# A transformer layer step on one core: another sequence between attention and experts, and another way to choose the experts

## Chip, core and metric

The kernel runs on one core of one Trainium2 chip. Its engines are PE (TensorE), DVE (VectorE), ACT (ScalarE), POOL (GpSimd) and SP (SyncE, which here only issues transfers); sixteen DMA engines move the data. The metric is the device time of one execution in microseconds, lower is better. All data are 32-bit floats.

## What is computed

One layer of a model with two kinds of tokens: a prompt of 512 tokens and 8 samples with one new token each, whose 4096 past keys and values lie in pages of a cache.

```python
x = x + ga1 * _merge_heads(attn, conv_y, gate_b, g_attn_out, g_conv_out, w_out)
h = _rms_norm(x, g_norm2) * (1.0 + sc2) + sh2
x = x + ga2 * _hier_moe(h, w_rg, b_rg, w_re, b_re, w_eg, w_eu, w_ed)
```

`_hier_moe` is the choice and the experts. A token has 4 group values and 32 expert values (8 for each group):

```python
gprob = jax.nn.softmax(glog, axis=-1)
g_oh = jax.nn.one_hot(jnp.argmax(glog, axis=-1), N_GROUPS)
gp = jnp.sum(gprob * g_oh, axis=-1, keepdims=True)
elog_sel = jnp.einsum('ng,nge->ne', g_oh, elog)
topv, topi = lax.top_k(jax.nn.softmax(elog_sel, axis=-1), TOP_K)   # TOP_K = 2
topv = topv / jnp.sum(topv, axis=-1, keepdims=True) * gp
```

An expert is silu(x wg) * (x wu), times wd, with x of 1024 and a hidden width of 256. There are 32 experts, 3 MB of weights each. At the end there is a last norm with its own scale `g_final` and shift. The kernel also writes keys, values, log forget values and convolution rows.

## The kernel before

The rows are five tiles: four of 128 prompt tokens and one with the 8 samples (`LATE` puts it last, as number 4). Each engine has its own list of work, written out by hand; engines wait for each other by counters (semaphores). On one engine nothing overtakes: what stands behind a wait waits too. On DVE, `step(...)` around an operation makes DVE wait for its end before the next one; operations without it follow each other freely.

The end of the attention still takes blocks of cached values: `values(n)` does n blocks of products, and `gather_values(b)` collects sample b's heads once ACT has copied them (`own_heads(b)`). A value block frees a buffer of a ring of seven, into which POOL fetches another. Between them stand:

* `out_tile(t, after)` and `out_part(t, half, k0)`: output product of tile t, in banks 4 and 5 (t even) or 6 and 7. After part number n of eight, a value block follows where n is in `after`.
* DVE `residual(i)`: adds this product to x. ACT `second_norm(i)`: sum of squares and root. DVE `second_norm(i)`: scale and shift, into one of two row buffers.
* ACT `rows_out(i)`: stores these rows to DRAM (`h_scratch`), from which the experts' rows are gathered later. PE `turn_rows(i)`, ACT `rows_turned(i)`: the rows transposed. PE `route(i)` and DVE `logits(i)`: 36 router values per token.
* The samples' attention output on the side: PE `sample_sums`, `sample_head_squares`, `out_samples_conv`, `out_samples`, with small steps on DVE and ACT; the last tile needs it.

Then comes the choice, for all five tiles at once, on DVE (`choose`, lines 1819 to 1868): greatest group, its eight expert values, two exponentials on ACT (`choice_exp`), first and second expert by `first_of`, weights, and `both_sum`, the running count of tokens for each expert. PE's `ranks` turns these into a place within the expert, DVE's `ranks` and `slots` compare it with 64 slots, and PE's `tables` gives for each expert the rows to gather, the rows to scatter and the weights. DVE's `read_tables` writes them, and POOL gathers the rows of expert after expert (L2190). Ahead of the ranks PE has eight products left that spread the last six modulation vectors over the partitions (`spread_narrow`, `spread_wide`), with copies on ACT; `last_scale` on DVE multiplies `g_final` into one of them.

Experts: five places for weights (`exp_w`), 3 MB each. SP's queue (L2341 for gate and up, L2345 for down) fills places 0 and 1 when the last value block is used, places 2 and 3 when the output weights have been used (`wo_part_done` 2), and place 4 in two parts; its down weights wait for `mod_scaled` 6, the end of `last_scale`, because `g_final` lay in the same memory. Expert e + 5 can be loaded when PE has used the weights of expert e (`gu_done`, `y_done`). PE's `turn_in`, `front_of` (gate and up), `turn_back` and `back_of` (down) follow each other expert by expert, with the products' evacuation on ACT and DVE; POOL scatters the results.

## Time and profile before

| | us |
|---|---|
| median of 3 runs | 898.41 |
| lowest, highest | 895.85, 902.39 |
| span of the profiled execution | 898.3 |
| PE busy | 764.2 (85%) |
| DVE busy | 532.6 (59%) |
| POOL busy | 260.4 (29%) |
| ACT busy | 171.3 (19%) |
| read from HBM | 304.42 MB, written 14.98 MB, together 356 GB/s over the span |

Shares of busy time are means over stages that have different limits: up to about 545 us the cache is read and the attention is done, from there to about 608 us the stage between attention and experts runs, and then the 32 experts. What an edit of the middle stage is worth is read from its own rows, and from what holds the experts up.

### The profile page before, as it was taken

The page shows a single profiled execution, that of the slowest core. Times are in us where ns is not written, and L with a number is a line of the kernel's source. Part 1 is how long each engine was busy: PE and PEld are TensorE (multiplying, and loading weights), DVE is VectorE, ACT ScalarE, POOL GpSimd, SP SyncE. Part 2 cuts the span into 40 slices and gives each one's busy share as a digit, 9 for nine tenths or more (in the row PEclk, how much of TensorE's full clock was granted, in tenths as well). Part 3 has the DMA queues.
Part 4 walks back from the last instruction along what each step waited for, and adds up shares of the span by engine and source line. Part 5 has one row for each costly group of instructions (what it writes and reads, how often), then busy time and mean ns, then how long its engine had stood idle before and what let it go on. Part 6 is the DMA issues. An engine that isn't in the chain of part 4 may idle for free.

```text
span 898.3 us, 9756 instructions
## 1 busy us (share of the span) xinstructions
PE 764.2 (85%) x3872; PEld 361.6 (40%) x3872; DVE 532.6 (59%) x659; ACT 171.3 (19%) x359; POOL 260.4 (29%) x271
## 2 busy tenths in 40 slices
PE   4979999789999999998997897858999888879720
PEld 1623333234444443334432434335555555545400
DVE  3196896878489997598799812561333222222238
ACT  3200211021131233132301210322111111111002
POOL 2462124334244342222355400002232212212100
PEclk9889999999999995585599798658999999999975
DMA  8999599998988999999989937655999999999733
GB/s 347 396 409 406 208 352 362 416 417 339 369 306 293 385 376 419 386 399 419 370 307 416 421 122 302 258 214 196 410 408 410 411 409 411 410 410 406 282 151 155
DMA packets 67140, 311.80 MB, mean 347 GB/s; under 512 B 12195, under 2 KB 12687, under 8 KB 42006
## 3 DMA queue, kind: packets, MB, share of 16 engines
q1 hardware_dynamic: 39994, 161.11, 45.6%
q0 software_dynamic: 24496, 145.65, 41.1%
q10 hardware_dynamic: 2604, 4.40, 1.3%
q8 instruction: 31, 0.51, 0.2%
q14 instruction: 15, 0.12, 0.0%
HBM read 304.42 MB, written 14.98 MB: 356 GB/s over the span
## 4 chain that ended last, share of the span: by engine, by line
PE 42%; DMA 25%; DVE 22%; issue 5%; SPq 3%; ACT 2%; POOL 1%; ACTq 0%; POOLq 0%; DVEq 0%
PE bank L556 8%; DVE R_kv L1512 6%; PE bank L974 6%; DMA R_kv<-in_w_expert_up_dram 5%; DVE R_sc L1514 5%; PE bank L521 4%; DMA R_kv<-in_cache_v_dram,kv_index 4%; PE bank L811 3%; PE bank L998 3%; DMA R_w<-in_w_expert_up_dram 3%; DMA R_q<-in_w_expert_up_dram 3%; DMA R_cm<-in_w_ada_dram 3%; DMA R_cm<-in_w_expert_up_dram 3%; PE bank L394 2%; DMA R_kv<-in_w_ada_dram 2%
## 5 line engine op out<-in xcount | busy, mean ns | idle before, releaser
L556 PE MATMUL bank<-R_h,R_w 128*128 128x512 f32 x320 | 145.2, 603 | 0.0
L1514 DVE TENSOR_REDUCE R_sc<-R_kv 128x32 f32<-128x2048 f32 x61 | 139.5, 2286 | 2.1
L2132 POOL DMA_INDIRECT R_kv<-in_cache_k_dram,kv_index x61 | 86.2, 1413 | 171.0 <-DVE R_sc L1514 102.5
L1512 DVE TENSOR_TENSOR R_kv<-R_kv,R_m 128x2048 f32<-128x2048 f32 x53 | 121.3, 2289 | 16.0 <-DMA R_kv<-in_cache_k_dram,kv_index 15.9
L2132 POOL DMA_INDIRECT R_kv<-in_cache_v_dram,kv_index x59 | 64.8, 1098 | 125.5 <-DVE R_sc L1514 65.6
L556 PEld LDWEIGHTS bank<-R_h,R_w 128*128 128x128 f32 x320 | 59.3, 192 | 76.5 <-issue 75.4
L2194 POOL DMA_INDIRECT expert_rows_scratch<-R_h,R_m x32 | 32.1, 1004 | 186.6 <-DVE R_h L1988 186.6
L521 PE MATMUL bank<-R_kv,R_sc 128*8 128x512 f32 x472 | 72.9, 705 | 12.9 <-DMA R_kv<-in_cache_v_dram,kv_index 12.9
L1979 DVE COPY R_h<-bank 128x128 f32<-128x128 f32 x32 | 9.3, 292 | 103.0 <-PE bank L990 103.0
L1983 DVE SCALAR_TENSOR_TENSOR R_h<-bank,R_m 128x512 f32<-128x512 f32 x32 | 24.0, 751 | 72.1 <-PE bank L998 72.1
L976 PE MATMUL bank<-R_kv,R_h 128*64 128x256 f32 x208 | 49.0, 390 | 0.0
L1400 ACT ACTIVATE R_h<-bank 64x256 f32<-64x256 f32 x32 | 12.1, 378 | 185.3 <-PE bank L976 185.3
L811 PE MATMUL bank<-R_w,R_cm 128*128 128x512 f32 x96 | 45.1, 607 | 1.7 <-issue 1.7
L2190 POOL DMA_INDIRECT R_t<-h_scratch,R_m x32 | 32.9, 1027 | 41.6 <-DVE R_m L1897 32.2
L663 PEld LDWEIGHTS bank<-R_q,R_t 128*128 128x128 f32 x160 | 26.7, 245 | 36.6 <-issue 35.2
L1070 ACT ACTIVATE R_h<-bank 128x512 f32<-128x512 f32 (+1 forms) x41 | 24.5, 597 | 63.7 <-PE bank L983 46.5
L974 PE MATMUL bank<-R_q,R_h 128*64 128x256 f32 x112 | 28.8, 416 | 7.2 <-DMA R_q<-in_w_expert_up_dram 6.5
L521 PEld LDWEIGHTS bank<-R_kv,R_sc 128*8 128x8 f32 x472 | 8.4, 90 | 61.1 <-issue 37.8
L663 PE MATMUL bank<-R_q,R_t 128*128 128x64 f32 x160 | 31.5, 343 | 1.4 <-DVE R_t L1692 0.9
L1070 ACT ACTIVATE R_t<-bank 128x512 f32<-128x512 f32 (+6 forms) x36 | 15.0, 420 | 86.3 <-PE bank L653 84.1
L556 PE MATMUL bank<-R_w,R_h 128*128 128x512 f32 x64 | 30.3, 617 | 0.0
L974 PE MATMUL bank<-R_kv,R_h 128*64 128x256 f32 x112 | 25.5, 380 | 5.4 <-DMA R_kv<-in_w_expert_up_dram 4.7
(377 smaller groups left out, 1267.5 us busy)
## 6 DMA issues: line engine op xcount, KB each, us to landing
R_cm<-in_w_ada_dram SPq DMA_DIRECT2D x19, 1024.0 KB, 9.5
R_kv<-in_w_expert_up_dram SPq DMA_DIRECT2D x13, 1024.0 KB, 22.9
R_kv<-in_w_expert_down_dram SPq DMA_DIRECT2D x13, 1024.0 KB, 22.5
R_w<-in_w_in_dram SPq DMA_DIRECT2D x12, 1024.0 KB, 11.8
R_w<-in_w_ada_final_dram SPq DMA_DIRECT2D x8, 1024.0 KB, 9.5
R_q<-in_w_expert_gate_dram SPq DMA_DIRECT2D x7, 1024.0 KB, 16.1
R_q<-in_w_expert_up_dram SPq DMA_DIRECT2D x7, 1024.0 KB, 22.6
R_q<-in_w_expert_down_dram SPq DMA_DIRECT2D x7, 1024.0 KB, 21.8
```

Source lines behind the costliest of these rows:

```text
L521: last = nc.tensor.matmul(out[32 * j:32 * j + H, :], scores[:, b, c * CH + j, :], kv_ring[ring_slot[g]][:, j, :], start=(c == 0), stop=(c ...
L556: last = nc.tensor.matmul(out, l, r, start=(k == 0), stop=(k == KD - 1))
L663: last = nc.tensor.matmul(bank[5][:, h * HD:(h + 1) * HD], probs_t[w % 2][:, b, :], v_r[:, b, h * HD:(h + 1) * HD], start=(b == 0), stop=( ...
L811: last = nc.tensor.matmul(bank[4 + 2 * (t % 2) + half][:, :], m, wo[k][:, half * 512:(half + 1) * 512], start=(k == 0), stop=(k == KD - 1))
L974: nc.tensor.matmul(bank[2 + xs][0:SLOTS, 0:DE], xe_t[xs][:, c, a, :], gw[:, a, c, :], start=(k == 0), stop=(k == 7))
L976: last = nc.tensor.matmul(bank[2 + xs][SLOTS:2 * SLOTS, 0:DE], xe_t[xs][:, c, a, :], uw[:, a, c, :], start=(k == 0), stop=(k == 7))
L1070: return nc.scalar.activation(out, in_, ACT.Copy, scale=scale)
L1512: V.tensor_tensor(keys[:, :, :], keys[:, :, :], spread(q, [P, CH, HW]), ALU.mult).then_inc(S["k_products"], 1)
L1514: V.reduce_sum(scores[:, b, s * CH:(s + 1) * CH, :], keys.rearrange("p r (h d) -> p r h d", h=H), AX.X)\
L2132: pool.indirect_dma_start(kv_flat[ring_slot[g]][:, :], None, k_rows if kind == "k" else v_rows, bass.IndirectOffsetOnAxis(kv_index[:, n:n ...
L2190: return pool.indirect_dma_start(x_e[s][:, :], None, h2_dram, bass.IndirectOffsetOnAxis(col, 0), bounds_check=2 * (T + B) - 1, oob_is_err= ...
L2194: return pool.indirect_dma_start(y_dram, bass.IndirectOffsetOnAxis(col, 0), y_e[s][:, :], None, bounds_check=4 * (T + B) - 1, oob_is_err=F ...
```

## The change

Three things are changed, in all five lists of work.

1. The sequence between the attention and the choice. PE does the third output tile (number 2) without value blocks and ahead of `gather_values(6)`; its two blocks and the four of tile 3 stand behind the first six parts of tile 3; `gather_values(7)` stands ahead of the last part; `out_samples_conv` stands ahead of `route(2)`. DVE does `second_norm(2)` right after `logits(1)`, `residual(3)` ahead of the samples' last steps, and `second_norm(4)` ahead of `logits(3)`. ACT does `second_norm(1)` and later `sample_exp(7)` and the `rows_out` earlier.
2. The choice. The greatest values are compared directly, without their exponentials; the group's differences and the difference of second and first go to ACT together, as one exponential over 25 elements (`odds`). Constants are made ahead (`numbers`). Ranks, comparisons and tables go over all five tiles, split by first and second choice instead of by prompt and samples. PE's last spreads are dealt around ranks and tables, and POOL starts at the first of the table readings. `last_scale` stands behind expert 1 on DVE.
3. The fifth place's up and down weights are asked for right after places 0 and 1, its gate weights where all three were, and `g_final`, now in other memory, once the tables are done.

The diff, cut to its core (of `choose`, `places` and DVE's `ranks` only the new lines stand here, and PE's new `ranks`, `counts` and `tables(c)`, which do the old products in another grouping, are left out):

```diff
-        rank_e = view(R_sc, 3488, [5, NE])
+        odds = view(R_sc, 3488, [5, NG + 1])
+        oh_rank = view(R_sc, 3488, [2, 5 * NE])
...
-        g_fin = view(R_kv, 9216, [D])
+        g_fin = view(R_t, 2048, [D])
...
+            out_tile(2, ())
             gather_values(6)
-            out_tile(2, (5, 7))
             turn_rows(1)
             route(1)
             values(2)
-            for k0 in range(0, KD, 2):
-                out_part(3, 0, k0)
-                if k0 != 4:
-                    values(1)
-            values(1)
+            out_tile_3 = [(half, k0) for half in range(2) for k0 in range(0, KD, 2)]
+            for half, k0 in out_tile_3[:6]:
+                out_part(3, half, k0)
+                values(1)
             sample_sums()
-            for k0 in range(0, KD, 2):
-                out_part(3, 1, k0)
+            out_part(3, 1, 4)
             gather_values(7)
+            out_part(3, 1, 6)
             turn_rows(2)
             sample_head_squares()
+            out_samples_conv()
             route(2)
-            out_samples_conv()
             out_samples()
...
             pe.wait_ge(b_loaded[1], 16)
-            spread_narrow(0, (6, 8, 10), bank[2]).then_inc(S["expand_done"], 1)
-            for j, i in enumerate((0, 6, 7, 3, 4, 5)):
+            for j, i in enumerate((6, 7, 3, 4, 5)):
                 spread_wide(6 + j, bank[i][:, :]).then_inc(S["expand_done"], 1)
-            pe.wait_ge(S["mod_spread"], 7)
-            spread_narrow(1, (6, 8, 10), bank[2]).then_inc(S["expand_done"], 1)
+            pe.wait_ge(S["route_in"], 2)
+            ranks()
+            pe.wait_ge(S["mod_spread"], 8)
+            counts()
+            spread_narrow(0, (6, 8, 10), bank[0]).then_inc(S["expand_done"], 1)
+            spread_wide(11, bank[6][:, :]).then_inc(S["expand_done"], 1)
+            for c in range(2):
+                pe.wait_ge(S["vals_ready"], c + 1)
+                last = tables(c)
+            last.then_inc(S["tabs_done"], 1)
+            pe.wait_ge(S["mod_spread"], 12)
+            spread_narrow(1, (6, 8, 10), bank[0]).then_inc(S["expand_done"], 1)
             pe.wait_ge(S["mod_spread"], 14)
-            pe.wait_ge(S["route_in"], 3)
-            ranks(0, NT)
-            ranks(NT, NT + 1)
-            nc.tensor.matmul(bank[0][:, 0:NE], ones[:, :], both_sum[:, NT, :], start=True, stop=False)
-            nc.tensor.matmul(bank[0][:, 0:NE], ones[0:B, :], both[0:B, NT, :], start=False, stop=True)\
-                .then_inc(S["rank_done"], 1)
-            pe.wait_ge(S["vals_ready"], 1)
-            tables(0, NT)
-            pe.wait_ge(S["vals_ready"], 2)
-            tables(NT, NT + 1).then_inc(S["tabs_done"], 1)
...
-            def choice_exp(i, values):
-                act.wait_ge(S["route_in"], i)
-                nc.scalar.activation(values, values, ACT.Exp).then_inc(S["route_exp"], 1)
+            def choice_exp():
+                act.wait_ge(S["route_in"], 1)
+                nc.scalar.activation(odds[:, :, :], odds[:, :, :], ACT.Exp).then_inc(S["route_exp"], 1)
...
+            second_norm(1)
             own_heads(6)
-            second_norm(1)
+            sample_exp(7)
             rows_out(1)
-            sample_exp(7)
             rows_turned(1)
             second_norm(2)
+            rows_out(2)
             own_heads(7)
             act.wait_ge(S["samp_norm_dve"], 2)
             nc.scalar.activation(o_q[:, :, :], o_t[:, :, :], ACT.Square).then_inc(S["samp_norm_act"], 1)
-            rows_out(2)
             rows_turned(2)
             act.wait_ge(S["samp_norm_psum"], 2)
             nc.scalar.activation(o_r[:, :, :], bank[2][:, 128:128 + C4 * B].rearrange("p (c b) -> p c b", c=C4),
                                  ACT.Sqrt, bias=eps[:, 0:1], scale=1.0 / HD).then_inc(S["samp_norm_act"], 1)
             second_norm(3)
+            rows_out(3)
             for half in range(2):
                 act.wait_ge(S["wo_part_done"], half + 1)
                 copy(o_m[half][:, :], bank[4 + half][:, :]).then_inc(S["samp_norm_act"], 1)
-            rows_out(3)
             rows_turned(3)
             second_norm(4)
             rows_out(4)
...
             nc.scalar.activation(tiny[:, :], eps[:, :], ACT.Exp)
-            last_samples(0, 9)
-            last_spread(0)
-            choice_exp(1, ge[:, :, :])
-            last_spread(1)
-            last_spread(2)
-            choice_exp(2, el[:, :, :])
-            last_spread(3)
-            last_spread(4)
-            last_spread(5)
+            last_spread(0, 9)
+            last_spread(1, 10)
+            last_spread(2, 11)
+            choice_exp()
+            last_spread(3, 12)
+            last_spread(4, 13)
+            last_samples(0, 14)
+            last_spread(5, 15)
             last_samples(1, 16)
...
-            def first_of(out, values, top_value, n, a, b):
-                step(V.reduce_max(one(top_value, a, b), values, AX.X))
-                step(V.tensor_tensor(out, values, wide(top_value, a, b, n), ALU.is_equal))
-                d = spread(desc[:, 8 - n:8].rearrange("p (o n) -> p o n", o=1), [P, b - a, n])
+            def first_of(out, values, top_value, n):
+                step(V.tensor_tensor(out, values, wide(top_value, 0, 5, n), ALU.is_equal))
+                d = spread(desc[:, 8 - n:8].rearrange("p (o n) -> p o n", o=1), [P, 5, n])
                 step(V.tensor_tensor(out, out, d, ALU.mult))
-                step(V.reduce_max(one(11, a, b), out, AX.X))
-                step(V.tensor_tensor(out, out, wide(11, a, b, n), ALU.is_equal))
-            def choose(a, b, i):
-                r = b - a
-                gl, gx, go, ex, es = lg[:, a:b, 0:NG], ge[:, a:b, :], g_oh[:, a:b, :], el[:, a:b, :], els[:, a:b, :, :]
+                step(V.reduce_max(one(5, 0, 5), out, AX.X))
+                step(V.tensor_tensor(out, out, wide(5, 0, 5, n), ALU.is_equal))
+            def numbers():
+                dve.wait_ge(S["consts_ready"], 6)
+                V.tensor_scalar(one(11, 0, 5), tok2[:, :], -FAR, None, ALU.add)
+                for c in range(2):
+                    V.tensor_scalar(one(9 + c, 0, 5), tok2[:, :], 2.0, 2.0 * c - FAR, ALU.mult, ALU.add)
+                step(V.memset(both_sum[:, 0, :], 0.0))
...
+            def choose():
+                gl = lg[:, :, 0:NG]
+                first, second = e_c[:, 0, :, :], e_c[:, 1, :, :]
...
+                step(V.reduce_max(one(0, 0, 5), gl, AX.X))
+                V.tensor_tensor(odds[:, :, 0:NG], gl, wide(0, 0, 5, NG), ALU.subtract)
+                first_of(g_oh[:, :, :], gl, 0, NG)
+                wide_g = spread(g_oh.rearrange("p t (g o) -> p t g o", o=1), [P, 5, NG, EPG])
+                step(V.tensor_tensor(els[:, :, :, :], lg[:, :, NG:NG + NE].rearrange("p t (g e) -> p t g e", g=NG), wide_g,
+                                     ALU.mult))
+                step(V.reduce_sum(el[:, :, :], els.rearrange("p t g e -> p t e g"), AX.X))
+                step(V.reduce_max(one(1, 0, 5), el[:, :, :], AX.X))
+                first_of(first, el[:, :, :], 1, EPG)
+                step(V.scalar_tensor_tensor(e_t[:, :, :], first, NEG, el[:, :, :], ALU.mult, ALU.add))
+                step(V.reduce_max(one(2, 0, 5), e_t[:, :, :], AX.X))
+                V.tensor_tensor(odds[:, :, NG], one(2, 0, 5), one(1, 0, 5), ALU.subtract).then_inc(S["route_in"], 1)
+                first_of(second, e_t[:, :, :], 2, EPG)
                 for c, chosen in enumerate((first, second)):
+                    last = V.tensor_tensor(oh[:, c, :, :].rearrange("p t (g e) -> p t g e", g=NG), wide_g,
+                                           spread(chosen.rearrange("p t (o e) -> p t o e", o=1), [P, 5, NG, EPG]), ALU.mult)
+                step(last)
+                step(V.tensor_tensor(both[:, :, :], oh[:, 0, :, :], oh[:, 1, :, :], ALU.add))
+                step(V.tensor_copy(both_sum[:, 1, :], both[:, 0, :]))
+                for t in range(1, NT):
+                    last = V.tensor_tensor(both_sum[:, t + 1, :], both_sum[:, t, :], both[:, t, :], ALU.add)
+                    if t < NT - 1:
+                        step(last)
                 last.then_inc(S["route_in"], 1)
...
+            def places():
+                by_token = lambda i: spread(one(i, 0, 5).rearrange("p (t o) -> p t o", o=1), [P, 5, NE])
                 for c in range(2):
+                    V.tensor_tensor(vals[:, c, :, 0:NE], oh[:, c, :, :], by_token(11), ALU.mult)
+                    V.tensor_tensor(vals[:, c, :, NE:2 * NE], oh[:, c, :, :], by_token(9 + c), ALU.mult)
+                dve.wait_ge(S["route_exp"], 1)
+                step(V.reduce_sum(one(3, 0, 5), odds[:, :, 0:NG], AX.X))
+                step(V.scalar_tensor_tensor(one(3, 0, 5), odds[:, :, NG], 1.0, one(3, 0, 5), ALU.add, ALU.mult))
+                step(V.reciprocal(one(7, 0, 5), one(3, 0, 5)))
+                step(V.tensor_tensor(one(8, 0, 5), odds[:, :, NG], one(7, 0, 5), ALU.mult))
                 for c in range(2):
...
+                    last = V.tensor_tensor(vals[:, c, :, 2 * NE:3 * NE], oh[:, c, :, :], by_token(7 + c), ALU.mult)
+                step(last)
+            def ranks():
+                dve.wait_ge(S["rank_done"], 1)
+                shared = bank[1][:, 192:192 + 5 * NE].rearrange("p (o n) -> p o n", o=1)
+                step(V.tensor_tensor(oh_rank[:, :, :], spread(shared, [P, 2, 5 * NE]),
+                                     oh.rearrange("p c t e -> p c (t e)"), ALU.mult))
+                step(V.reduce_sum(rank.rearrange("p c t -> p (c t)"),
+                                  oh_rank.rearrange("p c (t e) -> p (c t) e", e=NE), AX.X))
+            def slots(c):
+                return V.tensor_tensor(slot_is[:, c, :, :],
+                                       spread(slot_no[:, :].rearrange("p (o n) -> p o n", o=1), [P, 5, P]),
+                                       spread(rank[:, c, :].rearrange("p (t o) -> p t o", o=1), [P, 5, P]),
+                                       ALU.is_equal)
...
+            second_norm(2)
             sample_sum(7)
...
-            second_norm(2)
+            residual(3)
...
-            residual(3)
             logits(2)
             second_norm(3)
             residual(4)
+            numbers()
+            second_norm(4)
             logits(3)
-            second_norm(4)
             logits(4)
-            choose(0, NT + 1, 0)
-            ranks(0, NT, 2)
-            slots(0, NT).then_inc(S["vals_ready"], 1)
-            ranks(NT, NT + 1, 2)
-            slots(NT, NT + 1).then_inc(S["vals_ready"], 1)
-            dve.wait_ge(S["rank_done"], 3)
-            step(V.reduce_max(cnt_max[:, 0:1], bank[0][:, 0:NE], AX.X))
...
-            last_scale(scf_p, slice(0, P))
-            last_scale(scf_s, slice(96, 96 + B))
             dve.wait_ge(S["tabs_done"], 1)
             read_tables(0).then_inc(S["tabs_ready"], 1)
...
+                if e == 0:
+                    dve.wait_ge(S["mod_spread"], 8)
                 gated(e % 4, xs, e).then_inc(S["half_ready"], 1)
                 dve.wait_ge(S["half_ready"], e + 2)
                 weighted(e % 4, xs, e).then_inc(S["y_ready"], 1)
+                if e == 1:
+                    last_scale(scf_p, slice(0, P))
+                    last_scale(scf_s, slice(96, 96 + B))
...
-                V.tensor_scalar(g_idx[:, :], bank[2][:, 0:NE], far_half[:, 0:1], None, ALU.add)
+                V.tensor_scalar(g_idx[:, :], bank[2][:, 0:NE], far_half[:, 0:1], None, ALU.add).then_inc(S["route_in"], 1)
...
-            pool.wait_ge(S["tabs_ready"], 1)
+            pool.wait_ge(S["route_in"], 3)
             pool.wait_ge(h2_out[0], 48)
...
-            sp.dma_start(g_fin[:, :], row(g_final).to_broadcast([P, D])).then_inc(S["g_loaded"], 16)
+            sp.dma_start(exp_w[4][1].rearrange("p (a n) -> p a n", a=2), wu[4]).then_inc(unit_loaded[0], 16)
+            down(4, 4)
             sp.wait_ge(S["wo_part_done"], 2)
             for s in (2, 3):
                 gate_up(s, s)
                 down(s, s)
             sp.wait_ge(S["norm_sqrt"], 5)
             sp.wait_ge(S["sum_ready"], B)
-            gate_up(4, 4)
-            sp.wait_ge(S["mod_scaled"], 6)
-            down(4, 4)
+            sp.dma_start(exp_w[4][0].rearrange("p (a n) -> p a n", a=2), wg[4]).then_inc(unit_loaded[0], 16)
+            sp.wait_ge(S["tabs_done"], 1)
+            sp.dma_start(g_fin[:, :], row(g_final).to_broadcast([P, D])).then_inc(S["g_loaded"], 16)
             for e in range(WSLOTS, NE):
```

## Rows read from the trace of the kernel before

**Rows 1.** Windows: each engine's busy us (x instructions), PEclk, DMA share, GB/s.

```profile
552.70:581.10 28.40, 19.37 (x113) 11.77 (x116) 14.94 (x25) 8.18 (x18) 0.71 (x3) 0.66 0.73 286
...
607.85:623.24 15.39, 13.96 (x90) 8.27 (x92) 0.71 (x2) 3.83 (x6) 2.33 (x3) 0.83 0.46 168
623.24:862.00 238.76, 210.79 (x1448) 126.65 (x1444) 68.73 (x124) 28.65 (x59) 58.78 (x58) 0.97 0.95 381
```

**Rows 2.** Timeline, SP's queue: start, us, line, operation, target and source.

```profile
542.98 0.36 SPq L2341 DMA_DIRECT2D R_q<-in_w_expert_gate_dram  x1
...
575.19 0.68 SPq L2341 DMA_DIRECT2D R_kv<-in_w_expert_up_dram  x1
...
615.04 0.37 SPq L2341 DMA_DIRECT2D R_q<-in_w_expert_gate_dram  x1
...
623.24 0.34 SPq L2345 DMA_DIRECT2D R_q<-in_w_expert_down_dram  x1
...
629.85 0.34 SPq L2345 DMA_DIRECT2D R_kv<-in_w_expert_down_dram  x1
```

**Rows 3.** Timeline of PE: start, us, line, form; in brackets the idle time ahead.

```profile
508.49 1.05 PE L536 MATMUL bank<-sel,R_m 128*128 128x2 f32 x8 [0.73 <-ACT R_m L1070]
...
525.47 1.16 PE L870 MATMUL bank<-ident,R_t 128*128 128x128 f32 x8
527.80 1.98 PE L886 MATMUL bank<-R_h,R_sc 128*128 128x36 f32 x16 [1.17 <-ACT R_sc L1070]
...
556.37 1.97 PE L870 MATMUL bank<-ident,R_t 128*128 128x128 f32 x8 [3.68 <-DVE R_t L1793]
...
559.51 3.63 PE L886 MATMUL bank<-R_h,R_sc 128*128 128x36 f32 x16 [0.91 <-ACT R_sc L1070]
...
566.45 3.00 PE L856 MATMUL bank<-R_w,R_cm 128*8 128x512 f32 x16
...
571.13 1.16 PE L870 MATMUL bank<-ident,R_t 128*128 128x128 f32 x8
...
597.83 4.82 PE L904 MATMUL bank<-R_sc,R_t 128*128 128x96 f32 x20 [3.08 <-DVE R_t L1884]
607.85 1.10 PE L983 MATMUL bank<-ident,R_t 128*128 128x128 f32 x4 [5.20 <-DMA R_t<-h_scratch,R_m]
```

**Rows 4.** Windows of one us, PE alone: busy us, PEclk, DMA share, GB/s.

```profile
555.00:556.00 1.00, 0.00 (x0) 0.51 1.04 418
...
613.00:614.00 1.00, 1.00 (x12) 0.98 0.00 0
```

**Rows 5.** Timeline of DVE, from the third logits to the tables' reading.

```profile
575.48 0.20 DVE L1799 TENSOR_TENSOR R_h<-bank,R_h 128x36 f32<-128x36 f32 x1 [2.27 <-PE bank L886]
...
581.14 0.18 DVE L1824 TENSOR_REDUCE R_sc<-R_h 128x5 f32<-128x20 f32 x1
...
585.47 0.17 DVE L1836 TENSOR_REDUCE R_sc<-R_sc 128x5 f32<-128x20 f32 x1 [1.65 <-ACT R_sc L1337]
...
586.90 0.20 DVE L1812 TENSOR_REDUCE R_sc<-R_sc 128x5 f32<-128x40 f32 x1 [1.03 <-ACT R_sc L1337]
...
589.93 0.69 DVE L1846 TENSOR_TENSOR R_sc<-R_sc 128x160 f32<-128x160 f32 x2
...
591.22 0.64 DVE L1855 TENSOR_TENSOR R_t<-R_t,R_sc 128x32 f32<-128x32 f32 x3
...
592.80 0.56 DVE L1867 TENSOR_TENSOR R_sc<-R_sc 128x160 f32<-128x160 f32 x2
...
596.48 1.29 DVE L1884 TENSOR_TENSOR R_t<-R_m,R_sc 128x512 f32<-128x512 f32 x2
...
602.68 0.25 DVE L1891 TENSOR_SCALAR R_m<-bank,R_sc 128x32 int32<-128x32 f32 x1 [0.77 <-PE bank L904]
```

**Rows 6.** POOL's first gather (timeline), and landing times at the rows' scratch.

```profile
604.33 1.25 POOL L2190 DMA_INDIRECT R_t<-h_scratch,R_m  x1 [32.15 <-DVE R_m L1897]
```

```profile
DMA to landing us min/median/max: 2.7/6.8/7.9
```

112 lines of the change are left out of this document (34 added, 78 removed).

## Prediction

> **What bounds the kernel now.** I read three views. First the windows table, one row for each stretch behind the attention [rows 1]. From 623.24 to 862 the DMA engines are busy 95% of the time and move 381 GB/s: in the experts' stage the transfers set the pace. In front of it, from 552.7 to 581.1, they are busy 73%, and from 607.85 to 623.24 only 46%. So DMA time is lost before the first expert has freed its weight buffer, not afterwards.
>
> Then SP's queue [rows 2]. The fetch of expert weights begins at 542.98, when the last value block has been used. It fills five places and halts; the sixth expert's gate weights go out at 615.04, when expert 0 has done its gate and up products, and the next three MB at 623.24, when its down product is done. From there one expert takes 6.61 us on the engines (623.24 to 629.85) and calls for 3.15 MB of weights and about 0.5 MB of gathered and scattered rows, which at 381 / 0.95 = 401 GB/s are 9.1 us. The queue therefore never empties again, and the rest of the kernel has a fixed length: 898.3 - 623.2 = 275.1 us. The end moves with 623.24, microsecond for microsecond. The question is how much earlier expert 0 starts.
>
> Last, the timelines of PE and DVE between 504 and 608 [rows 3 to 6], for the serial chain: turned rows, router product, norm, choice, ranks, tables, gather, expert 0.
>
> **Part 1, the sequence of the stage.** In before, PE waits 0.73 us in front of the gathering of sample 6, for ACT's copy [rows 3]; in after the third output tile stands between them, and the wait is covered by 14 us of products. Later PE has nothing to do for 3.68 us until 556.37, because DVE does the norm of rows 2 only after the samples' work, which needs sample 7's gathering [rows 3]. In after that norm stands right behind `logits(1)`: its input `x1` exists at about 526, ACT's root at about 529, the rows at about 531.5, twenty microseconds before they are needed. PE's work itself is unchanged (eight value blocks are only dealt out differently), so `turn_rows(2)` starts at 556.37 - 3.68 - 0.73 = 551.96: **4.4 us earlier**.
>
> The clock comes with it. The granted clock fell to 0.51 in the microsecond 555 to 556, 2.3 us into this pause [rows 4]; at 571.13, after 8 us of products of 512 columns, `turn_rows` is short again [rows 3]. At the lower level (1.2 GHz) `turn_rows` took 1.97 us instead of 1.16 and `route` 3.63 instead of 1.98 [rows 3]. In after the pause is gone; what is left is the copy between turn and product, 1.17 us at 527.8, after which `route` still took 1.98 [rows 3]. I therefore take the full level up to the samples' products. Before, from `turn_rows(2)` to `turn_rows(3)`: 571.13 - 556.37 = 14.8 us. After: turn 1.1 and copy 1.2 (554.3), the samples' convolution products 1.7 (half of the 3.3 from the end of `route(2)` at 563.1 to 566.45, at the lower level), `route(2)` 1.9 (557.9), then DVE does `logits(2)` and the norm of rows 3 (2.9, ready at 560.9). PE meanwhile does the samples' attention products until 559.6 and then waits, since ACT now sends rows 3 out (0.4) before it copies the two halves (two of 0.6; the second product can start at 562.4 and takes 0.9). `turn_rows(3)` starts at 563.3: 11.3 us, **3.5 us less**. ACT's order costs about 1.4 us here, which is in the sum.
>
> From `turn_rows(3)` to the end of `logits(4)` it was 581.14 - 571.13 = 10.0 us, of which DVE waited 2.27 for `route(3)` before it could begin norm 4 [rows 3, 5]. In after norm 4 stands ahead of `logits(3)`; it now waits for ACT (turned rows out 1.1, square and root 1.5) instead: 563.3 + 1.1 + 1.1 + 1.5 + 2.8 (norm) = 569.8, then turn, copy, product and sum 2.8: 572.6. That is 9.3 us, **0.6 us less**. `numbers()` (four small operations, 0.5 us) lies inside ACT's 1.5 us and is free; uncovered it would cost 0.5. Together part 1 gives 8.5 us.
>
> **Part 2, the choice.** From 581.14 to the last running sum at 591.86 took 10.7 us, 2.68 of them two waits for exponentials on ACT [rows 5]. In after I count, with the distances of the same forms in before (0.21 for 5 to 20 elements, 0.23 for 40, 0.36 for 160, 0.46 for the reduction to 40): first maximum 0.2, difference 0.1, group 0.85, selection 0.82, maximum 0.23, first place 0.93, mask and maximum 0.46, difference 0.1, second place 0.93, the two masks 0.64, their sum 0.34, running sums 0.86: **6.5 us**. The one exponential goes to ACT at 3.9 and is wanted at 7.5; ACT has three copies in front of it (over at 2.7), so it is hidden.
>
> Then `places()` 2.5 us, `ranks()` two operations over 320 elements (bounds 0.43, the row for 256 less, and 0.69, that for 512; I take 0.52 each), and each comparison over 640 elements, which before does not have: two of 512 took 1.29 [rows 5], so 0.8 each. `vals_ready` is 1 at 10.9 and 2 at 11.6 us. PE however has ranks (1.5), counts (1.15) and four spread products (2.4) to do after 6.5: it is free at 11.7, and this ends last by a hair. The 20 table records took 4.82 at the lower level [rows 3]; I keep that. Tables done at 16.5 us behind `logits(4)`; before 602.65 - 581.14 = 21.5. **5.0 us less.** The two last spreads of PE and ACT behind it (1.9 and 1.8, done at 20.3) lie beside the gather, which lands at 21.1: slack 0.8, price zero.
>
> Without a wait between them two operations over 160 elements take 0.56 us, with it 0.69 [rows 5]; about nine such pairs in after are priced by the first. The Trainium skill, VectorE: DVE Perf Modes, section "The DRAIN you can't avoid", says that leaving out the semaphore between operations saves nothing. By it the choice would cost about 0.6 us more; this trace disagrees with it, and the sum goes by the trace.
>
> POOL now waits for the first of five table readings: 0.25 instead of 0.85 us after PE [rows 5, 6]: **0.6 us less**. From there to PE's `turn_in(0)` it stays 4.3 us.
>
> **Part 3, the fifth place.** Its up weights went out at 575.19 [rows 2], its down weights once DVE had the final scales; expert 4 is reached at about 636 (four times 6.6 behind expert 0). They had time already: zero gain. The loads now start when the last value block is used, about 546 instead of 543, because that block moved behind; 8.4 MB end at 567, the other 7.3 MB at 585, and the first is needed at 595. `g_final` (0.5 MB) goes out with the tables' end, into an idle queue: zero. Behind SP's new wait for the tables stands only expert 5, wanted 25 us later. The POOL queue's last value load waits for a block used at about 528 instead of 521 and is needed at 545: covered. The store of rows 4 needs at most 7.9 us [rows 6] and has 20. The two final scales (2.46 us) now stand behind expert 1 on DVE; `hid` of expert 2 comes 2.5 us later and PE waits about 1.2 us, while the DMA queue holds more than that: zero; if the queue were not full, 1.2 us.
>
> **Sum.** 898.3 - 8.5 - 5.0 - 0.6 = 884.2 us. This execution (898.3) stands at the median of the runs (898.4), so I forecast **884.5 us**.
>
> **Rivals.** *The clock does not hold* (chance 0.15). It falls in the 2.3 us between 552.0 and 554.3 or in PE's wait at 559.6. At the lower level turn, convolution, `route` and attention products cost up to 0.8 + 1.7 + 1.7 of the chain, and the two sums 1 more: 5 us of part 1 go, 889.4. For it: it fell 2.3 us into a pause. Against: turn, pause of 1.17 and product at 525 to 530 ran at the higher level throughout [rows 3].
> *Only the choice pays* (0.10). DVE stands at sample 6's columns until PE is through tile 2, and if that or the ACT order holds back rows 2 and 3, part 1 gives some 2 us: 890.7 to 892.7, within 1%. Against: twenty microseconds of slack for rows 2.
> *Better than the sum* (0.06). The clock stays full through the tables: 2.4 less there, about 1.3 in the spreads and turns: 880.5.
> *Slower than before* (0.04). The clock stays at the lower level into the experts. With its products doubled an expert takes about 12.5 us (estimate from 6.6), against 9.1 for its transfers, so each costs 3.4 us; from the fifth such expert on the 14 are lost, and seven give 884 + 24 = 908. In before the clock was back at 0.98 in the microsecond 613 to 614, 6 us after expert 0's rows were turned [rows 3, 4], which speaks against it.
> The sum as forecast: 0.65 (881 to 888).
>
> **Chances and range.** About 9 us (1%) is what a measurement can tell from no change; the border is 889.4. Faster by more: 0.65 + 0.06 + half of the clock's 0.15 = 0.79. Within: 0.07 + 0.10 = 0.17. Slower: 0.04. The range takes in the better case and the clock case with the runs' own spread: 879 to 891.
>
> **What would show it.** PE's turn of expert 0's rows at 593 to 595 (was 607.85); SP's sixth gate load at 601; down product's load at 609. PE: no wait over 1.5 us from 505 to 559. PEclk 1.0 from 552 to 560. DVE: last table comparison 11.6 us after `logits(4)`. The stretch from SP's load of 623.24 to the end again 275 us. If that stretch is longer by more than 2 us, the argument of the full queue is wrong; if `turn_rows(3)` starts later than 566, it is part 1's clock.

## The result

| | before | after |
|---|---|---|
| median us | 898.59 (895.85 to 905.65, 10 runs) | 891.85 (884.48 to 893.94, 10 runs) |
| span of the profiled execution | 898.3 | 890.1 |

The ratio is 0.992, with a 95% interval of 0.9891 to 0.9949. The change makes the kernel 0.8% faster, 6.7 us; forecast were 884.5 us, that is 14 us. The range (879 to 891) is missed by 0.9 us, and the time falls within the 1% that the forecast gave 0.17. Executions can fall into a slower state of the chip, and all medians, ranges and ratios below leave these out.

**The end still moves with expert 0.** SP's queue, after (timeline: start, us, line, operation; the rows of before are [rows 2]):

```profile
546.78 0.36 SPq L2342 DMA_DIRECT2D R_q<-in_w_expert_gate_dram  x1
...
550.31 0.43 SPq L2363 DMA_DIRECT2D R_kv<-in_w_expert_up_dram  x1
...
606.74 0.37 SPq L2342 DMA_DIRECT2D R_q<-in_w_expert_gate_dram  x1
...
614.93 0.34 SPq L2346 DMA_DIRECT2D R_q<-in_w_expert_down_dram  x1
...
621.55 0.34 SPq L2346 DMA_DIRECT2D R_kv<-in_w_expert_down_dram  x1
...
629.25 0.34 SPq L2346 DMA_DIRECT2D R_w<-in_w_expert_down_dram  x1
```

The down weights of the sixth expert go out at 614.93 instead of 623.24, 8.3 us sooner, and the rest lasts 890.1 - 614.9 = 275.2 us (before 275.1). So what is missing was lost ahead of this row. Expert 2 stands 7.70 us behind expert 1 (621.55 to 629.25) where 6.61 were usual: the two final scales on DVE, hidden by the full queue as forecast.

**Stage by stage.** In the table below, a stage runs from the start of one of PE's operations to that of the next; "logits(4)" and "tables" are ends.

| stage | before | forecast | after | missing |
|---|---|---|---|---|
| `turn_rows(0)` to `turn_rows(2)` | 58.5 | 54.1 | 56.2 | 2.1 |
| to `turn_rows(3)` | 14.8 | 11.3 | 12.8 | 1.5 |
| to logits(4) | 10.0 | 9.3 | 9.9 | 0.6 |
| to the tables' end | 21.5 | 16.5 | 18.9 | 2.4 |
| to `turn_in(0)` | 5.2 | 4.6 | 4.8 | 0.2 |
| to the load of 623.24 / 614.93 | 15.4 | 15.4 | 15.5 | 0.1 |

The last column adds up to 6.9 us. The profile of after began this part 1.1 us earlier (`turn_rows(0)` at 496.79, not 497.86), ahead of everything that the change touches: 14.1 - 6.9 + 1.1 = 8.3.

PE's timeline of after, the rows that answer to [rows 3]:

```profile
519.16 0.95 PE L536 MATMUL bank<-sel,R_m 128*128 128x2 f32 x8
519.97 1.12 PE L870 MATMUL bank<-ident,R_t 128*128 128x128 f32 x8
522.27 3.06 PE L886 MATMUL bank<-R_h,R_sc 128*128 128x36 f32 x16 [1.17 <-ACT R_sc L1073]
525.26 1.90 PE L521 MATMUL bank<-R_kv,R_sc 128*8 128x512 f32 x8
526.93 1.94 PE L521 MATMUL bank<-R_q,R_sc 128*8 128x512 f32 x8
528.79 2.44 PE L811 MATMUL bank<-R_w,R_cm 128*128 128x512 f32 x4
531.16 1.04 PE L521 MATMUL bank<-R_q,R_sc 128*8 128x512 f32 x8
...
553.00 1.04 PE L870 MATMUL bank<-ident,R_t 128*128 128x128 f32 x8
...
563.06 2.80 PE L861 MATMUL bank<-R_m,sel 128*8 128x512 f32 x4 [2.11 <-ACT R_m L1073]
565.78 1.81 PE L870 MATMUL bank<-ident,R_t 128*128 128x128 f32 x8
...
582.21 0.80 PE L893 MATMUL bank<-R_sc,earlier 128*128 128x128 f32 x2 [3.78 <-DVE R_t L1852]
...
585.47 1.88 PE L746 MATMUL bank<-R_p,selb 32*8 32x512 f32 x6
587.29 2.07 PE L741 MATMUL bank<-R_p,selp 32*128 32x512 f32 x2
589.29 5.31 PE L910 MATMUL bank<-R_sc,R_t 128*128 128x96 f32 x20
...
599.43 0.89 PE L985 MATMUL bank<-ident,R_t 128*128 128x128 f32 x3 [3.02 <-DMA R_t<-h_scratch,R_m]
```

The pause of 3.68 us before `turn_rows(2)` is gone, as forecast. But `route(1)` behind the copy's pause of 1.17 us now takes 3.06 us (1.98 in before, behind the same pause), and two value blocks 1.90 and 1.94 instead of 1.04. The granted clock says why. One-microsecond windows of PE, after: busy us, PEclk, DMA share, GB/s:

```profile
522.00:523.00 1.00, 0.73 (x7) 0.96 0.00 0
523.00:524.00 1.00, 1.00 (x7) 0.50 0.00 0
...
529.00:530.00 1.00, 1.00 (x2) 0.63 0.52 213
530.00:531.00 1.00, 1.00 (x3) 1.00 0.88 320
```

From 523 to 530 TensorE ran at 1.2 GHz. Against the usual durations the rows lose 1.1 + 0.9 + 0.9 + 0.4 = 3.3 us. (The table has 2.1 for this stage, because the clock came up earlier at its start than in before, at 506 instead of 508 and for three microseconds from 499 on.) That is the forecast's rival of the clock, in a place where it was ruled out by one execution that showed it up. From 563 to 605 the clock is down again, but for 568 to 570 and 578 to 581 (2.80 us for the samples' sums).

DVE's part of the choice came out as summed (timeline of after; compare [rows 5]):

```profile
575.73 0.18 DVE L1832 TENSOR_REDUCE R_sc<-R_h 128x5 f32<-128x20 f32 x1
...
581.50 0.65 DVE L1852 TENSOR_TENSOR R_t<-R_t,R_sc 128x32 f32<-128x32 f32 x3
...
585.19 0.49 DVE L1878 TENSOR_REDUCE R_sc<-R_sc 128x10 f32<-128x320 f32 x1
585.71 1.56 DVE L1882 TENSOR_TENSOR R_t<-R_m,R_sc 128x640 f32<-128x640 f32 x2
...
594.63 0.25 DVE L1888 TENSOR_SCALAR R_m<-bank,R_sc 128x32 int32<-128x32 f32 x1 [7.09 <-PE bank L910]
```

The last running sum ends 6.4 us behind logits(4) (forecast 6.5), the comparisons take 0.78 each (0.8), and they end at 11.5 (11.6). Yet the tables start at 13.6, not 11.7. PE is late, not DVE: ranks and counts took 3.26 us (582.21 to 585.47; summed 2.65), and the narrow and the one wide spread together 3.82 (summed 2.4). The three narrow products took 1.88 us, as summed. The wide one is the surprise: one vector (x2) takes 2.07 us, where in before six together (x12) took

```profile
582.63 3.78 PE L741 MATMUL bank<-R_p,selp 32*128 32x512 f32 x12
```

which I had divided by six. The tables then took 5.31 instead of 4.82. 0.6 + 1.4 + 0.5 = 2.5, the 2.4 of the table.

### The profile page after: what moved, and what is told of

It is laid out like the page before. It is cut to its first block, busy times and chain, and to the rows that moved or that the text cites. A ratio compares the mean times of both kernels' runs of the same rounds, so it can differ in the third digit from the quotient of the medians.

```text
span 890.1 us, 9738 instructions
## 1 busy us (share of the span) xinstructions
PE 755.3 (85%) x3872; PEld 357.9 (40%) x3872; DVE 529.3 (59%) x642; ACT 171.1 (19%) x358; POOL 266.3 (30%) x271
## 4 chain that ended last, share of the span: by engine, by line
PE 40%; DMA 31%; DVE 20%; issue 5%; SPq 3%; ACT 2%; POOL 1%; POOLq 0%; ACTq 0%; DVEq 0%
PE bank L556 9%; PE bank L976 6%; DMA R_kv<-in_cache_v_dram,kv_index 6%; DVE R_kv L1513 6%; DMA R_kv<-in_w_expert_up_dram 5%; DVE R_sc L1515 5%; PE bank L521 4%; DMA R_kv<-in_cache_k_dram,kv_index 3%; PE bank L811 3%; PE bank L1000 3%; DMA R_w<-in_w_in_dram 3%; DMA R_w<-in_w_expert_up_dram 3%; DMA R_q<-in_w_expert_up_dram 3%; DMA R_cm<-in_w_expert_up_dram 3%; DMA R_cm<-in_w_ada_dram 2%
## 5 line engine op out<-in xcount | busy, mean ns | idle before, releaser
L2133 POOL DMA_INDIRECT R_kv<-in_cache_k_dram,kv_index x61 | 88.0, 1443 | 163.2 <-DVE R_sc L1515 96.9
L2133 POOL DMA_INDIRECT R_kv<-in_cache_v_dram,kv_index x59 | 67.9, 1152 | 134.9 <-DVE R_sc L1515 82.5
L2191 POOL DMA_INDIRECT R_t<-h_scratch,R_m x32 | 32.8, 1026 | 38.5 <-DVE R_m L1888 28.9
L976 PE MATMUL bank<-R_q,R_h 128*64 128x256 f32 x112 | 28.9, 417 | 8.4 <-DMA R_q<-in_w_expert_up_dram 7.6
```

The source lines that it names most:

```text
L976: nc.tensor.matmul(bank[2 + xs][0:SLOTS, 0:DE], xe_t[xs][:, c, a, :], gw[:, a, c, :], start=(k == 0), stop=(k == 7))
L2133: pool.indirect_dma_start(kv_flat[ring_slot[g]][:, :], None, k_rows if kind == "k" else v_rows, bass.IndirectOffsetOnAxis(kv_index[:, n:n ...
L2191: return pool.indirect_dma_start(x_e[s][:, :], None, h2_dram, bass.IndirectOffsetOnAxis(col, 0), bounds_check=2 * (T + B) - 1, oob_is_err= ...
```

## Experiments

Two theories stand against each other. **Theory A**: the steps hold, and the missing microseconds are the lower clock (above all in PE's light work and waits) and the lone wide spread. **The rival**: the sequence itself is worth little, and another engine's order takes back what PE's pause gave. Part 3 is worth nothing in both. The timings are medians. The experiments were run in four groups, each with its own executions of the kernel before beside it; a difference between two groups is less certain than one within a group.

### Parts one by one

e1_sequence is before with part 1 alone, e2_old_sequence is after with before's sequence, e3_fifth is before with part 3 alone, and after_again is after itself. The core of e1 (e2 undoes the same lines in after):

```diff
+            out_tile(2, ())
             gather_values(6)
-            out_tile(2, (5, 7))
...
+            V: second_norm(2)
             sample_sum(7)
```

(`V:` marks DVE's list.) e3's core:

```diff
-            gate_up(4, 4)
-            sp.wait_ge(S["mod_scaled"], 6)
-            down(4, 4)
+            sp.dma_start(exp_w[4][0].rearrange("p (a n) -> p a n", a=2), wg[4]).then_inc(unit_loaded[0], 16)
```

> Only part 1 of the change: before's choice and fifth place, after's sequence on PE, ACT and DVE. Theory A (the clock ate part 1): in the changed kernel turn_rows(2) came at 553.0 and the choice began at 575.7, 5.4 us earlier than in before, of which 1 to 3 us were a start of the stage that lay earlier anyway, so alone the sequence brings 3 to 4 us against before, about 895, with the granted clock at its lower level for some microseconds between 520 and 530 and again from about 563. Theory B (the sequence keeps what was forecast, and the loss is in the choice): 8 to 9 us less, about 890. Theory C (only the choice pays): within 1 us of before.

> The changed kernel with before's sequence (parts 2 and 3 alone). The changed kernel's own rows give 18.9 us from the last logits to the tables' end (21.5 in before) and 4.8 instead of 5.2 to the turn of expert 0's rows. Theory A: 3 us less than before, about 895.5; the tables wait for PE, whose single wide spread takes 2.07 us at the lower clock. Theory B (the choice brings nothing): as before. Theory C (only the choice pays): all of the changed kernel's gain, 892.

> Only part 3: the fifth place's up and down weights asked for after the second place, g_final in other memory and loaded once the tables are done, last_scale behind expert 1. Theory A: PE's expert 2 comes 1.1 us later but the DMA queue is full, the 2.5 us of last_scale were beside the tables; 0 within 1 us. Rival: the loads and the late scales cost what the sum did not see, 2 to 5 us more than before, which would explain half of the miss.

> The changed kernel once more, beside the other three on the same chip: 0.992 of before, 6 to 8 us less. If the parts add up (theory A) e1, e2 and e3 sum to this within 2 us.

Measured, beside 899.1 for before: e1 896.5 (ratio 0.9964, interval 0.9934 to 0.9995), e2 895.8 (0.9986, 0.9951 to 1.0022), e3 898.9 (0.9988, 0.9953 to 1.0022), after 890.6 (0.9921, 0.9886 to 0.9955). So part 3 shows no gain and no loss that these runs resolve, as forecast. Part 1 gives 2.7 us on top of before and 5.2 on top of the rest (895.8 - 890.6); forecast were 8.5. The choice gives 3.3 alone by the medians, but 1.3 by the ratio, whose interval holds 1: alone it isn't clear of the noise. On top of the sequence it gives 5.9 (896.5 - 890.6), which is; forecast were 5.6. The profiles agree on its stage: from logits(4) to the tables' end before's choice takes 21.5 us in before, e1 and e3, and the new one 18.9 in e2 and in all three profiles of after, 2.6 us less.

The profiles differ where the clock does. The second execution of after has no dip behind `turn_rows(1)`; PE, one-microsecond windows of after_again:

```profile
523.00:524.00 1.00, 1.00 (x11) 1.00 0.00 0
...
570.00:571.00 1.00, 1.00 (x18) 0.50 1.05 430
```

and `turn_rows(1)` to `turn_rows(2)` takes 29.8 us in it (by the forecast's terms 29.2: before's 30.90, less the pause of 3.68, plus two value blocks of 0.98), against 33.0 in the profiles of after and e1. The same instructions in the same order lose 3.2 us in one execution and not in another. The old sequence took 30.9 us there in before, e2 and e3, and kept the clock behind this pause in all three.

Stage by stage after_again still misses 0.4, 0.6, 0, 2.4, 0.2 and 0.4 us of the forecast, 4.0 in sum, though nothing is lost behind `turn_rows(1)`. So the late start of the tables is in every execution, and the clock's dip comes on top in some.

The old sequence also shows a difference that the forecast passed over. Ahead of the turn it has a value block and output products; in after the change has put `gather_values(6)` there, eight products of two columns (519.16 above). Before:

```profile
524.49 1.04 PE L521 MATMUL bank<-R_q,R_sc 128*8 128x512 f32 x8
```

So light work in front of the pause grew by 0.95 us through the change itself. Whether that is why the clock falls there in after is not shown: no run moves this gather alone.

### Mending the three losses

Four versions of after. e4 does the last wide spread together with the other five, in a free bank; e5 puts one of the value blocks that follow `route(1)` into the pause ahead of it; e6 fills PE's waits with 13 spare products of 512 columns, which nobody reads, in unused banks; e7 is all three and one more spare product.

```diff
 e4
-            for j, i in enumerate((6, 7, 3, 4, 5)):
+            for j, i in enumerate((6, 7, 3, 4, 5, 0)):
...
-            spread_wide(11, bank[6][:, :]).then_inc(S["expand_done"], 1)
 e5
             turn_rows(1)
+            values(1)
             route(1)
-            values(2)
+            values(1)
 e6
+            def dense(n, moving, out):
+                for _ in range(n):
+                    nc.tensor.matmul(out, ones[:, :], moving, start=True, stop=True)
...
             turn_rows(3)
+            dense(1, exp_w[0][0][:, 0:512], bank[3][:, :])
             route(3)
+            dense(2, exp_w[0][0][:, 0:512], bank[3][:, :])
             turn_rows(4)
```

> The changed kernel, but the last wide spread stands with the other five, ahead of the ranks, in bank 0, where it shares the array with them (five and a half of its kind took 0.6 each there, 2.07 alone). Theory A: PE is free for the tables 2.0 us earlier; they are then bound by DVE's comparisons. 2 us less than the changed kernel, 889.5. Rival (the tables wait for DVE anyway): no change.

> The changed kernel, but one of the two value blocks behind route(1) stands between turn_rows(1) and route(1), in PE's wait of 1.17 us for ACT's copy. Theory A (a dip of the granted clock between 523 and 530 cost 3 us in the changed kernel's profile): the wait is filled and the clock stays up there, 1 to 3 us less than the changed kernel where the dip falls, turn_rows(2) 2 to 4 us earlier against the start of output tile 2. Rival (the clock falls anyway, and the pause alone counts): 1 us less.

> The changed kernel with 13 products of 512 columns, whose results nobody reads, in PE's waits behind 553: one before the samples' products, two before their sums, one and two around route(3), four before the ranks, three before expert 0. Each takes 0.9 us at the full clock and stands in a wait of about its length. Theory A (the clock ate the gain): the granted clock stays at 1.0 from 553 to expert 0, the sums, turns, tables (5.3 to 2.7) and expert 0's first products run at full speed, 5 to 7 us less than the changed kernel, 885.5. Rival (the chain is bound by DVE, ACT and latencies; the clock hides beside them): within 1 us, or 2 to 5 us more, as extra work in the queue.

> The three edits together, with one more spare product ahead of the tables. Theory A: they add up, since the tables' 2 us only show where PE's spreads do not already run at the full clock: 8 to 10 us less than the changed kernel, 882 to 884, faster than before by 1.7% or more. Rival: no better than the best of the three.

Measured, beside 899.8 for before: e4 891.7 (0.9911, 0.9879 to 0.9943), e5 888.5 (0.9885, 0.9834 to 0.9936), e6 889.8 (0.9875, 0.9824 to 0.9926), e7 **879.5** (0.9801, 0.9742 to 0.986).

e4's stage is 2.0 us shorter, exactly the term (PE's timeline of e4):

```profile
569.08 3.32 PE L741 MATMUL bank<-R_p,selp 32*128 32x512 f32 x12
...
579.15 1.89 PE L746 MATMUL bank<-R_p,selb 32*8 32x512 f32 x6
580.97 5.31 PE L910 MATMUL bank<-R_sc,R_t 128*128 128x96 f32 x20
```

Six spreads take 3.32 us where five and one took 3.02 + 2.07, and the tables start 11.6 us behind logits(4), where the forecast had 11.7 for after. In the median it does not show: 891.7 against 890.6 to 891.9 of after in its three groups. The row is certain, its effect on the time of many executions is below what 12 runs resolve, and the expectation was missed.

e7 is 10 to 12 us faster than after (879.5, and 881.0 below, against 890.6 to 891.9), more than its expectation of 8 to 10. Against the same medians e4 gives nothing, e5 2 to 3 and e6 1 to 2; by the ratios it is 0.9, 3.2 and 4.1. After has no executions in this group, and none of the three is clear of the noise alone, so it isn't shown that e7 is more than its parts. e6 missed its expectation (885.5, with the clock up throughout): in its profile the clock fell behind `turn_rows(1)` (526 to 533), where no spare product stands, and twice more among the spare products (576 to 584, 590 to 598). In e7's two profiles it stayed up from 507 on.

In e6's profile the spare products also cost time, once the clock had fallen (PE's timeline of e6):

```profile
579.31 5.88 PE L825 MATMUL bank<-R_q,ones 128*128 128x512 f32 x8
585.04 0.38 PE L899 MATMUL bank<-R_sc,earlier 128*128 128x128 f32 x2
```

The four of them took 5.88 us instead of 3.70 in e7, and the ranks behind them began 2.0 us after DVE's last running sum, which had ended at 583.0. In e7 they began with it.

PE's windows by stage, first after, then the second run of e7 (stage limits at each kernel's own marks: `turn_rows(1)` to `turn_rows(2)`, to logits(4), to the tables' end, and `turn_in(0)` to the down weights' load):

```profile
519.97:553.00 33.03, 31.86 (x166) 0.90 0.29 106
553.00:575.69 22.69, 15.73 (x115) 0.82 1.02 414
575.69:594.60 18.91, 15.13 (x53) 0.59 0.66 267
599.43:614.93 15.50, 14.06 (x90) 0.83 0.46 164
```

```profile
519.86:548.79 28.93, 28.73 (x167) 1.00 0.33 120
548.79:569.46 20.67, 19.22 (x127) 1.00 1.02 411
569.46:583.10 13.64, 12.26 (x63) 1.00 1.02 415
587.94:601.32 13.38, 11.95 (x90) 1.00 0.51 189
```

With PEclk at 1.00 throughout, the four stages take 4.1, 2.0, 5.3 and 2.1 us less. That is not all clock: 0.9 of the first is the filled pause (28.9 against after_again's 29.8) and 2.0 of the third the spread's place. The tables' own row in it:

```profile
580.13 2.97 PE L916 MATMUL bank<-R_sc,R_t 128*128 128x96 f32 x20 [0.18 <-DVE R_t L1896]
```

2.97 us instead of 5.31.

### Taking e7 apart

e8 is e7 without the spare products, e9 without the value block in the pause, and e10 has ACT's copies of the samples' halves ahead of `rows_out(3)` (with one spare product less there), since ACT's order was priced at 1.4 us. after_third is after once more.

```diff
 e8, at all seven places
-                dense(2, exp_w[0][0][:, 0:512], bank[3][:, :])
 e10
-            rows_out(3)
             for half in range(2):
                 act.wait_ge(S["wo_part_done"], half + 1)
                 copy(o_m[half][:, :], bank[4 + half][:, :]).then_inc(S["samp_norm_act"], 1)
+            rows_out(3)
```

> e7 without its spare products: the wide spread early and the value block in the wait, no extra work. Theory A: the tables end 16.9 us behind the last logits, as in e4, and turn_rows(2) comes 29 us behind turn_rows(1), as in e5, but the clock is down from about 562 to the first expert; 3 to 4 us less than the changed kernel, 887 to 888.5, so that the spare products are worth 8 us of e7's 12. Rival (the two moves make e7, the spare products nothing): 880.

> e7 without the value block in the wait. Theory A: a dip between 523 and 533, as in the profiles of the changed kernel and of e6, costs 3 to 4 us where it falls, the rest is as in e7: 881 to 883. Rival (the fill is worth only its 1 us): 880.5.

> e7, but ACT sends rows 3 out after the two copies of the samples' sums, where before had it, and one spare product less ahead of the sums. Theory A: PE's sums then wait for the products alone, not for DVE's norm 3, and turn_rows(3) comes 1 to 2 us earlier; 1 to 2 us less than e7, 878. Rival: residual(4) waits for the norm on DVE anyway and nothing changes.

> The changed kernel a third time, beside these three: 0.992 of before. Its profile shows whether the dip behind turn_rows(1) (there in the first profile, not in the second) comes again; with it turn_rows(1) to turn_rows(2) is 33 us, without it 29.8.

Measured, beside 899.0 for before: e8 887.0 (0.9878, 0.9817 to 0.9939), e9 882.8 (0.9845, 0.9784 to 0.9906), e10 882.7 (0.9822, 0.9765 to 0.9879), after 890.6 (0.9913, 0.9878 to 0.9949). Within this group the wide spread early and the value block are together worth 890.6 - 887.0 = 3.6 us. The spare products are worth 887.0 - 880.3 = 6.7 us against e7 (880.3 is the median of its twelve executions, all in other groups) and 4.3 against e10. In the profiles, from `turn_rows(2)` to the down weights' load, e8 takes 60.9 us and e7 52.5 in both of its profiles: 8.4, as e8's expectation had it.

The value block's 882.8 - 880.3 = 2.5 us is not clear of the noise. The profiles show what it does: in e9 the clock falls again behind `turn_rows(1)` (520 to 527), and that stage takes 33.0 us instead of 28.9. The clock of e9 fell a second time, from 571 to 578, right where four spare products stand, and the ranks began 2.0 us behind DVE, as in e6.

e10 shows 1.1 us of ACT's order in its row (`turn_rows(2)` to `turn_rows(3)` 10.75 us instead of 11.87), but its clock was down at 578 to 591, the tables took 5.15 us, and the time is not better than e7's: the expected 878 was missed. after_third lost the clock behind `turn_rows(1)` again (33.0 us).

### What the sequence is worth when the clock stays up

The open point was whether part 1 was mis-sized or lost to the clock. e11 is e7 with before's sequence; its 16 spare products stand in that sequence's waits.

```diff
-            out_tile(2, ())
             gather_values(6)
+            out_tile(2, (5, 7))
...
             gather_values(7)
+            dense(4, wo[0][:, 0:512], bank[3][:, :])
             turn_rows(2)
```

> The sequence of before, with everything else of the version all_three: new choice, last wide spread among the counts, value block in route(1)'s wait, and 16 spare products (a row of ones times 512 columns into unused banks, never read) in PE's waits: 4 before turn_rows(2), 1 before route(3), 3 before turn_rows(4), 4 before ranks, 1 before tables, 3 before expert 0. Theory A (the sequence is worth what the forecast summed for it, 8.5 us, once the clock stays up in both): the clock stays at 1.0 from the value blocks to expert 0, turn_rows(2) starts 30 to 31 us after turn_rows(1) instead of 28.9, the next two turns follow 14 to 15 us and 9 to 10 us later, and the time is 6 to 8 us above all_three's: 886 to 888. Rival (the sequence is worth only what the run with it alone gave, about 2.7 us, clock or no clock): 881 to 883. If the spare products don't hold the clock in the old sequence, with its waits of over 4 us before turn_rows(2) and the later samples, the windows show under 0.75 there and the run says nothing on either.

> The version all_three a second time, on the chip of the run above and in more rounds, as its partner. Theory A: 879 to 881, ratio to before 0.978 to 0.982, PEclk at 1.0 from turn_rows(1) to expert 0, turn_rows(2) 28.9 us after turn_rows(1), release of expert 0 at 601 to 605. Rival (the 879.45 of the first time was a lucky six runs; the clock falls in some executions here too): 882 to 886, with a stretch of low clock in the profile between 523 and 600.

Measured, beside 900.7 for before: e11 891.2 (882.2 to 892.0; ratio 0.986, 0.9798 to 0.9921), e7 881.0 (878.0 to 886.2; 0.9783, 0.9731 to 0.9836). e7 came out as expected. e11 takes 10.1 us more and lies above both of its expectations (886 to 888, and 881 to 883). Its clock did not stay up, so this difference is not the sequence's alone. The windows of e11, same stages:

```profile
524.83:554.87 30.04, 29.70 (x161) 1.00 0.43 166
554.87:577.31 22.44, 20.40 (x122) 0.85 0.92 363
577.31:594.59 17.28, 16.10 (x63) 0.74 0.56 226
600.43:613.73 13.30, 11.87 (x91) 1.00 0.52 185
```

Here the two executions have the clock up alike as far as `turn_rows(2)`, and from `turn_rows(0)` it takes 58.0 us in e11 and 54.0 in the second e7: 4.1 us, the forecast's 4.4. Behind it the sequence gives at most 1.0 us up to `turn_rows(3)` (12.8 against 11.9) and 0.8 up to logits(4), since e11's clock was down from 558 to 566. In sum 5.9 us up to the choice, not 8.5.

The other 4.6 us between the two profiles (3.6 up to the tables' end, 1.0 up to `turn_in(0)`) lie where both do the same work: e11's clock fell at 585. (2.0 us more is an earlier start of this part.) The 1.0 us is again the price of spare products at the lower clock (PE's timeline of e11):

```profile
596.33 4.26 PE L825 MATMUL bank<-R_q,ones 128*128 128x512 f32 x6
600.43 0.63 PE L999 MATMUL bank<-ident,R_t 128*128 128x128 f32 x4
```

Expert 0's turn follows three spare products without a pause, 4.7 us after POOL began the gather (595.7). In e7 it waited 1.1 us for the gather and began 3.7 us after it (584.2, 587.94). Whether the old sequence makes the fall at 585 likelier, or it happened so, six runs don't tell. One of e11's executions (882.2) came near e7's.

## Why the forecast was wrong, point by point

**The frame held.** "The end moves with 623.24, microsecond for microsecond": in sixteen profiles that load went out between 601.3 and 623.2, and what followed lasted 275 to 278 us. Part 3 at zero held (e3), and so did the place of the two final scales and the cover of `last_scale`.

**Which steps failed.** Three, all of them terms of the sum. In every profile of after the tables start 1.9 us and end 2.4 us later than summed, above all by "four spread products (2.4)", which took 3.8. The step to `turn_rows(3)` was 0.6 us short at the full clock. And the full clock "up to the samples' products" was lost behind `turn_rows(1)` in two of after's three profiles, 3.2 us each. The first two are most of the 4.0 us that after_again lacks without a dip.

**Part 1, the pause of 4.4 us.** Right in size: 4.1 us in the pair e11 and e7, and 4.5 from `turn_rows(0)` to `turn_rows(2)` in the pair e2 and e4 (57.1 and 52.6), whose clock goes almost alike. What failed is the sentence "I therefore take the full level up to the samples' products". It rested on a single execution, and of the old sequence, in which turn, pause of 1.17 us and `route` kept the clock. In after, e1, e6, e9 and the third profile of after the clock fell at this place, in after_again and e4 it did not, at the same pause. With a value block in the pause (e5, e7 twice, e8, e10, e11) it fell in none of six profiles. The cost, 3.2 us per execution that has it, belonged in the sum or, at even odds, in half; it stood only in a rival of 0.15.

**Part 1, the base.** From `turn_rows(0)` to the choice before's profile takes 83.3 us. The same sequence takes 80.6 in e2, 80.4 in e3 and 80.5 in e11. So 2.7 to 2.9 of the 8.5 us that the forecast gave the sequence were that one execution's clock (down to 508, and from 555 to 569). This moves what the sequence is said to be worth, not the forecast time: the stages of after were summed for themselves.

**Part 1, "3.5 us less" up to `turn_rows(3)`.** Two mistakes. The first is this base: before's profile took 14.8 us, e2 and e3 13.4 and 13.3, against which 11.3 is 2.0 to 2.1 less, not 3.5. The second made the time too short. The step "the second product can start at 562.4" forgot the first: both wait for a copy, and each takes 0.94 us, so they leave one after the other. At the full clock this stage takes 11.9 us in e7 and in after_again, not 11.3. After's 12.8 has 0.9 us of clock in it (2.80 us for four instructions that take 1.88 in e7).

**Part 1, up to logits(4).** 9.9 against 9.3; in after_again 9.3, and 8.8 with the clock up in e7. The term was right between the two, and the clock decides.

**Part 2, the choice.** DVE's 42 operations up to the second comparison were priced right to 0.1 us, the tables' start was not: "four spread products (2.4)" is the failed term. The price of the wide one, 0.6, was the mean of six that ran together (on four groups of 32 rows), taken for one that runs alone (2.07 us). Ranks and counts were 0.6 us short, the tables 0.5. "This ends last by a hair" was the warning: with PE and DVE 0.1 us apart, an error on PE's side is paid in full, and it was on PE's side.

**The rule on the drain.** The Trainium skill, VectorE: DVE Perf Modes, section "The DRAIN you can't avoid", says that operations chained without semaphores cannot skip the drain; by the forecast's estimate that would have made the choice 0.6 us longer. After's two operations without a wait again take 0.56 us, and the choice ended at 6.4 us: the trace goes on disagreeing with that. The section also says that a next operation that is not held starts earlier, and this is what the rows show. (The forecast has no working for its 0.6; nine pairs at 0.69 - 0.56 = 0.13 us would be 1.2. The sum didn't use it.)

**The rivals.** "Only the choice pays" named nearly this time (890.7 to 892.7) and is not what happened: by the medians the sequence paid 2.7 and 5.2 us, the choice 3.3 and 5.9. "The clock does not hold" (889.4) is part of the mechanism. Of its two places the first, behind `turn_rows(2)`, kept the clock in after's profile. At the second, the wait ahead of the samples' sums, it fell (563) and cost 0.9 us, not 5. The dearest dip, behind `turn_rows(1)`, had been ruled out, and at the tables the lower level was already in the sum. How many of these places an execution loses varies. Over after's 33 executions the time and the mean granted clock go together (correlation -0.66), which fits; it doesn't prove that the clock makes all of their spread. "Better than the sum" (880.5, by a clock that stays full through tables and turns) has e7's number, 880.3, by luck: e7 needed work that holds the clock and gains 2.9 us by the moved spread and the filled pause, while the forecast's own sum was 4.0 us short even without a dip.

The Trainium skill, TensorE: Matmul & The Clock Gate, section "What's actually happening", says that the lower clock is the default, that activity lifts it, and that the watch runs on its own, not from the kernel's start. This case's trace agrees in part: with 512-column products in the waits the clock stayed up in both profiles of e7, but it fell among them in e6, e9, e10 and e11; and the same gap lost it in one execution and not in another. The chance of 0.15 was too low for a stage made of such gaps, as five of seven profiles without the filled pause show.

What stays open: the exact share of the clock in the 7.4 us between forecast and median, since after has profiles of only three executions; what `gather_values(6)` ahead of the turn does to the clock; and e4's 2.0 us, seen in its rows and not in its median.

## What to carry to other kernels

A row at the full clock from one execution isn't a price for the next: where a stage consists of short transposes, narrow products and waits for other engines, cost it at both levels, and compare a second profile before a difference is booked as the edit's. Price an instruction alone from a row where it runs alone; the mean of a group that runs together is a bound from below. Look too at what stands in front of a pause in the new order, not only at the pause. And once the work of such a stage is in order, the cheapest gain may be to fill its waits, first with products that are there anyway (a value block: no dip in six profiles, five in seven without it), then with products that nobody needs: 4 to 7 us here, for 14 products in PE's idle time. The second is a bet: where the clock fell all the same, these products took up to 1.8 times as long and stood in the way, 2.0 us ahead of the ranks and 1.0 ahead of expert 0.
